# GpSimd's subtractions for the low parts of weight units: four pieces of 256 columns in place of one of 1024

## The chip, the cores and the metric

The kernel runs on the 8 cores of one Trainium2 chip. Each core has five engines with an instruction queue each: TensorE (PE; its weight loads are listed as PEld), VectorE (DVE), ScalarE (ACT), GpSimd (POOL) and SyncE (SP), which here only issues DMAs. The metric is the device time in microseconds (us) of the slowest core.

## The reference

Two transformer blocks in float32 over 512 tokens of 1024 channels. Cut to what matters here:

```python
h = rmsnorm(x, g_pre) * (1 + scale) + shift        # scale, shift, gate from silu(c) @ w_ada
proj = h @ w_in                                     # retention, sparse attention, gates
x = x + gate * rmsnorm(mixed @ w_out, g_post)
# second block
proj = rmsnorm(x, g_mix) @ w_in_2                   # conv, block attention, memory attention, gates
merged = sum(sigmoid(g_i + b_i) * (y_i @ w_br_i))   # conv, moba, mem
x = x + merged @ w_o
a, b = split(rmsnorm(x, g_ffn) @ w_up, 2)           # 1024 -> 2 * 2816
x = x + (silu(causal_dwconv3(a, ...)) * b) @ w_down
```

## The kernel before

**Split matmuls.** Every projection is made in split precision: a value is cut into a high part (rounded to the type fp32r) and a low part (value minus high). For each block of 128 input channels TensorE runs three matmuls into one bank: high by high, high by low, low by high. In the feed-forward part some panels pack two halves of the rows and need two.

**Weight units.** The weights come in 93 units of 128 partitions x 2048 columns (1 MB). A unit lands by DMA in one of up to nine raw slots (`raw_ring`). ScalarE writes its high part in two halves of 1024 columns (`high`, L1448), into a slot of `hi_ring`; the low part is made in the same two halves by `low` (L857) into `lo_ring`. The slots of the rings lie in the tensors w_hi and w_lo, and later also in a_hi and a_lo; raw slots lie in the tensors raw and arena. So in the rows, w_lo<-raw,w_hi, a_lo<-arena,a_hi and their like at L857 are all the same subtraction of 128x1024.

**Who makes the low part.** Units 0 to 27 belong to the part of the kernel that every core does for all 512 tokens; there GpSimd makes both halves. Units 28 to 92 are the "own" part, in which each core does only 64 tokens of its own and 4 before them (68 rows); there GpSimd makes half 0 and VectorE half 1, from 600 us on. That is 56 + 65 = 121 subtractions on GpSimd and 65 on VectorE. TensorE waits for `lo_ready` (GpSimd) before the first half of a unit and for `lo_dve_ready` (VectorE) before the second; SP waits for both before it refills the raw slot.

**Order.** A plan written out by hand (`make_plan`) gives beats (a token tile by a unit) and steps (transposes, attention, norms) in a fixed order; each engine walks through it in order. On VectorE the lows of coming units stand between the evacuations, norms and convolutions of the current ones, so that whatever stands ahead holds back all that is behind. GpSimd has little besides the lows: subtractions of 128x512 for the first activations (`h_low`, L1049), of 64x512 for the queries (L1065), one of 128x2048 for the keys (L1096), products of 128x512 (L1074), and one gather.

**Places of which the prediction speaks.** L1799 on VectorE is the product with `w_ada` and its sum (24 of them, 128x1024), at the start. L1852 to L1855 and L1887, L1894 on VectorE are the rotary products and copies of the first panels. L1928, L1929 and L1951 gather the gated branches of the own part (68x512). L1959 and L1965 are `convolve`: in a feed-forward group of four channel tiles, 4 TENSOR_SCALAR (L1959) and then 8 SCALAR_TENSOR_TENSOR (L1965), each 128x64, in order. L2142, L2145 and L2146 make the activation of a group and its parts. ScalarE's L1556 (the silu) waits for the last L1965, and the low half of a unit stands behind it on VectorE. A full feed-forward group uses six units: two and two for the up projections, two for the down projection.

Of the kernel before, what the change touches and what calls it, by code (L numbers as in the profile page):

```python
# [27 lines left out]
ALU = mybir.AluOpType  # L28
ACT = mybir.ActivationFunctionType
F32 = mybir.dt.float32  # L30
# [567 lines left out]
def build(nc, t_in, x1_rows, out):  # L598

    pl = make_plan()  # L600
    beats, steps, units, count = pl.beats, pl.steps, pl.units, pl.count
    NU = len(units)
    with ExitStack() as ctx:
# [31 lines left out]
        def view(start, size, pat=None, **kw):  # L635
            v = kib(arena, start, size)
            return v.rearrange(pat, **kw) if pat else v
# [79 lines left out]
        raw_ring = [halves(v) for v in (raw[:, 0], raw[:, 1], view(0, 8), view(8, 8), view(24, 8), view(32, 8))]  # L717
# [17 lines left out]
        at = 0  # L735
# [88 lines left out]
        n = 0  # L824
# [27 lines left out]
        def low(V, eng, u, half):  # L852

            eng.wait_ge(hi_ready, 2 * u + half + 1)
            z = slice(2 * half, 2 * half + 2)
            hi, lo = hi_ring[pl.w_slot[u]], lo_ring[pl.w_slot[u]]
            return V.tensor_tensor(lo[:, z].rearrange("p k n -> p (k n)"), raw_ring[pl.raw_slot[u]][:, half],  # L857
                                   hi[:, z].rearrange("p k n -> p (k n)").bitcast(F32), ALU.subtract)

        def units_of(name):  # L860
            return sorted({b["u"] for b in beats if b["name"] == name})
# [94 lines left out]
        with nc.Block() as block:  # L956
# [80 lines left out]
            def _(pool):  # L1037

                def lows(u):

                    for half in (range(2) if u < OU else (0,)):
                        low(nc.gpsimd, pool, u, half).then_inc(lo_ready, 1)
# [10 lines left out]
                for n in range(NT):  # L1053
                    h_low(n)
                low(nc.gpsimd, pool, 1, 0).then_inc(lo_ready, 1)
                h_low(NT)
                low(nc.gpsimd, pool, 1, 1).then_inc(lo_ready, 1)
                for n in range(NT + 1, 2 * NT):
                    h_low(n)
# [1260 lines left out]
```

## Time and profile before

| | |
|---|---|
| runs of the kernel before | 888.73, 898.25, 926.15 us, median 898.25 |
| profiled execution | span 891.1 us on the slowest core (877.2 to 891.1 over the 8 cores) |
| TensorE matmul busy | 755.4 us, 85% |
| VectorE busy | 557.0 us, 63% |
| ScalarE busy | 388.5 us, 44% |
| GpSimd busy | 358.4 us, 40% in 151 instructions |
| share of the last-ending chain | PE 58%, DVE 23%, issue 7%, ACT 5%, DMA 4%, POOL 2% |
| granted TensorE clock, die 0 and die 1 | 0.864 and 0.879 of full speed |

The span runs from the first to the last instruction; no time apart from the span is listed for the profiled execution. The chain that ended last is followed back from the last instruction to whatever released each step, so an engine can be busy a lot and be rarely on it. A duration in the profile includes time in which a started instruction is held up: two subtractions of one shape with durations of 1.2 and 3.4 us did the same work.

### The profile page before, as it was taken

How to read it: one execution, taken by the hardware profiler on the slowest of the kernel's cores; microseconds unless marked ns; L12 is line 12 of the kernel's file. 1: busy time of each engine (PE TensorE's matmuls, PEld its weight loads, DVE VectorE, ACT ScalarE, POOL GpSimd, SP SyncE). 2: the span in 40 equal slices, each digit the busy share in tenths (PEclk: the TensorE clock that was granted, in tenths of full speed). 3: DMA queues.
4: the chain of work that ended last, by engine and by line, in shares of the span. 5: the costliest groups of instructions: out<-in, count | busy, mean ns of one | idle time of the engine just before them, and what ended most of it. 6: DMA issues, size and time to landing. Idle time of an engine off the chain costs nothing.

```text
span 891.1 us, 10061 instructions; the slowest of 8 cores (877.2 to 891.1 us)
## 1 busy us (share of the span) xinstructions
PE 755.4 (85%) x3525; PEld 569.9 (64%) x3525; DVE 557.0 (63%) x915; ACT 388.5 (44%) x623; POOL 358.4 (40%) x151
## 2 busy tenths in 40 slices
PE   0386889888998999999999978998689987866785
PEld 0365779667776777787788866884445654544563
DVE  1888940675535645555342463429965697899996
ACT  3540110433333344532047563437465655765552
POOL 0363411442202210222035685339542574567772
PEclk9898765787898999999889999887778887868777
DMA  8993910111011101111036345375647798567830
GB/s 233 342 304 108 284 47 1 47 48 49 4 44 48 47 3 48 48 48 48 1 103 229 131 159 188 109 240 174 234 149 243 245 321 295 190 229 252 278 137 12
DMA packets 27233, 127.41 MB, mean 143 GB/s; under 512 B 3472, under 2 KB 8080, under 8 KB 16176
## 3 DMA queue, kind: packets, MB, share of 16 engines
q1 hardware_dynamic: 19808, 113.46, 38.2%
q10 hardware_dynamic: 7088, 13.03, 4.8%
q8 instruction: 29, 0.48, 0.2%
q0 software_dynamic: 288, 0.28, 0.1%
q14 instruction: 20, 0.16, 0.1%
HBM read 123.36 MB, written 2.36 MB: 141 GB/s over the span
## 4 chain that ended last, share of the span: by engine, by line
PE 58%; DVE 23%; issue 7%; ACT 5%; DMA 4%; POOL 2%; SPq 1%; ACTq 0%; DVEq 0%; POOLq 0%
PE pj L1155 32%; PE po L1402 5%; DVE arena L1959 4%; PE sc L1212 3%; DMA arena<-in_ada_t 3%; DVE arena L1799 3%; PE pt L1359 2%; PE sc L1243 2%; DVE a_lo L857 2%; ACT a_hi L1448 2%; DVE w_lo L857 1%; PE sc L1246 1%; DVE arena L1965 1%; PE po L1386 1%; PE pt L1307 1%
## 5 line engine op out<-in xcount | busy, mean ns | idle before, releaser
L857 POOL TENSOR_TENSOR w_lo<-raw,w_hi 128x1024 fp32r<-128x1024 f32 x69 | 176.3, 2566 | 402.6 <-ACT w_hi L1448 402.4
L1155 PE MATMUL pj<-w_hi,a_hi 128*128 128x512 f32 (+2 forms) x492 | 217.8, 443 | 32.6 <-DVE w_lo L857 14.9
L1155 PE MATMUL pj<-w_hi,a_lo 128*128 128x512 f32 (+2 forms) x492 | 206.2, 419 | 0.0
L1155 PE MATMUL pj<-w_lo,a_hi 128*128 128x512 f32 (+2 forms) x492 | 206.1, 419 | 0.0
L1155 PEld LDWEIGHTS pj<-w_hi,a_hi 128*128 128x128 f32 (+1 forms) x492 | 99.3, 202 | 56.5 <-DVE w_lo L857 16.5
L1155 PEld LDWEIGHTS pj<-w_hi,a_lo 128*128 128x128 f32 (+1 forms) x492 | 99.2, 202 | 26.7 <-issue 2.0
L1448 ACT ACTIVATE w_hi<-raw 128x1024 fp32r<-128x1024 f32 x82 | 83.8, 1052 | 65.5 <-PE pj L1155 62.1
L1155 PEld LDWEIGHTS pj<-w_lo,a_hi 128*128 128x128 f32 (+1 forms) x492 | 99.7, 203 | 19.5 <-issue 1.2
L857 POOL TENSOR_TENSOR a_lo<-arena,a_hi 128x1024 fp32r<-128x1024 f32 x28 | 77.0, 2752 | 48.2 <-ACT a_hi L1448 48.1
L1501 ACT ACTIVATE arena<-sc,nmax 128x512 f32<-128x512 f32 (+5 forms) x76 | 40.7, 538 | 109.1 <-PE pt L1359 51.4
L1982 DVE TENSOR_REDUCE nmax<-sc 128x1 f32<-128x512 f32 (+5 forms) x76 | 36.2, 504 | 64.1 <-PE sc L1252 56.0
L857 DVE TENSOR_TENSOR a_lo<-arena,a_hi 128x1024 fp32r<-128x1024 f32 x28 | 65.8, 2354 | 3.9 <-ACT a_hi L1448 3.5
L1402 PE MATMUL po<-arena 128*128 128x64 f32 (+2 forms) x400 | 55.0, 286 | 8.9 <-ACT arena L1587 6.8
L1402 PEld LDWEIGHTS po<-arena 128*128 128x128 f32 (+1 forms) x400 | 51.4, 199 | 13.0 <-issue 9.0
L1448 ACT ACTIVATE a_hi<-arena 128x1024 fp32r<-128x1024 f32 x56 | 56.5, 1050 | 5.3 <-PE pj L1155 2.3
L857 POOL TENSOR_TENSOR w_lo<-arena,w_hi 128x1024 fp32r<-128x1024 f32 x17 | 47.0, 2763 | 28.4 <-ACT w_hi L1448 28.4
L1155 PE MATMUL pj<-a_hi 128*68 128x512 f32 x100 | 45.8, 458 | 6.5 <-DVE a_lo L2151 6.5
L1799 DVE CUSTOM_DVE_ANT_0 arena<-arena 128x1024 f32<-128x1024 f32 x24 | 40.9, 1740 | 16.4 <-DMA arena<-in_ada_t 16.0
L1155 PE MATMUL pj<-a_lo,a_hi 128*68 128x512 f32 x100 | 44.5, 445 | 0.0
L1155 PE MATMUL pj<-a_hi,a_lo 128*68 128x512 f32 x100 | 44.1, 441 | 0.0
L857 DVE TENSOR_TENSOR w_lo<-arena,w_hi 128x1024 fp32r<-128x1024 f32 x17 | 32.8, 1932 | 15.9 <-ACT w_hi L1448 15.7
L1448 ACT ACTIVATE w_hi<-arena 128x1024 fp32r<-128x1024 f32 x34 | 34.4, 1049 | 17.1 <-PE pj L1155 10.7
(276 smaller groups left out, 1228.5 us busy)
## 6 DMA issues: line engine op xcount, KB each, us to landing
raw<-in_weights SPq DMA_DIRECT2D x48, 1024.0 KB, 5.5
arena<-in_weights SPq DMA_DIRECT2D x45, 1024.0 KB, 7.8
arena<-in_ada_t SPq DMA_DIRECT2D x12, 1024.0 KB, 10.7
arena<-in_x SPq DMA_DIRECT2D x1, 2048.0 KB, 14.0
arena<-in_cmp_w_k ACTq DMA_DIRECT2D x1, 2048.0 KB, 10.8
arena<-in_cmp_w_v ACTq DMA_DIRECT2D x1, 2048.0 KB, 18.7
arena<-in_x ACTq DMA_DIRECT2D x1, 2048.0 KB, 11.3
x_rows<-arena ACTq DMA_DIRECT2D x4, 512.0 KB, 4.0
```

The lines of the kernel that those rows point to most:

```text
L857: return V.tensor_tensor(lo[:, z].rearrange("p k n -> p (k n)"), raw_ring[pl.raw_slot[u]][:, half], hi[:, z].rearrange("p k n -> p (k n)") ...
L1155: mm = pe.matmul(dst, st[x], mv[y], start=b["first"] and i == 0 and z == 0, stop=b["last"] and i == last and z == 2)
L1212: mm = pe.matmul(dst[:, o:o + 64], w1[:, v, q, P * m:P * m + P], cmv[:, v, q].rearrange("p g n -> p (g n)"), start=q == 0, stop=q == 15)
L1243: pe.matmul(dst[:, o:o + w], q_pair[other, h, qs], k_lo[other, blk, 0:w], start=False, stop=False)
L1246: mm = pe.matmul(dst[rows, o:o + n], q[p, qs], kk[p, 0:n], start=True, stop=s["fam"] == "mem")
L1359: mm = pe.transpose(pt[:, P * b:P * b + m], prob[0:m, k % 2, o + P * jb:o + P * jb + P], ident[0:m, 0:m])
L1402: mm = pe.matmul(po[0:m, w * i:w * i + w], probT[:, k % 2, P * b:P * b + m], v[:, jb], start=jb == 0, stop=jb == nb - 1)
L1448: A(hi_ring[pl.w_slot[u]][:, 2 * half:2 * half + 2].rearrange("p k n -> p (k n)"), raw_ring[pl.raw_slot[u]][:, half], ACT.Copy).then_inc(h ...
L1501: ins = A(prob[rows, k % 2, o:o + n], sc[k % 2][rows, o:o + n], ACT.Exp, bias=nmax[rows, k % 4, i:i + 1], accum_out=rsum[rows, k % 4, i:i ...
L1799: ins = V.tensor_tensor_reduce(out=ada_t[:, s, m], in0=ada_t[:, s, m], in1=crow, scale=1.0, scalar=0.0, op0=ALU.mult, op1=ALU.add, accum_o ...
L1959: ins = V.tensor_scalar(dst[q], u[q][:, -n:], w(2, q), bias(q), ALU.mult, ALU.add)
L1982: ins = V.tensor_reduce(nmax[z, k % 4, i:i + 1], sc[k % 2][z, o:o + n], AX_X, ALU.max, negate=True)
```

## The change

`low` builds the subtraction for half a unit. On VectorE (step 1024) it stays one instruction. On GpSimd it becomes four of 256 columns, one behind the other; only the last one signals `lo_ready`, as the one instruction did.

```diff
-            return V.tensor_tensor(lo[:, z].rearrange("p k n -> p (k n)"), raw_ring[pl.raw_slot[u]][:, half],
-                                   hi[:, z].rearrange("p k n -> p (k n)").bitcast(F32), ALU.subtract)
+            to, value = lo[:, z].rearrange("p k n -> p (k n)"), raw_ring[pl.raw_slot[u]][:, half]
+            part = hi[:, z].rearrange("p k n -> p (k n)").bitcast(F32)
+            step = 256 if V is nc.gpsimd else 1024
+            for at in range(0, 1024, step):
+                ins = V.tensor_tensor(to[:, at:at + step], value[:, at:at + step], part[:, at:at + step], ALU.subtract)
+            return ins
```

The wait for `hi_ready` stays once in front, no other engine's program changes, and no instruction changes its place. GpSimd's 121 lows become 484 instructions.

## Rows read from the trace of the kernel before

**Rows 1.** The page: busy us, share of the span and instructions of each engine.
```profile
PE 755.4 (85%) x3525; PEld 569.9 (64%) x3525; DVE 557.0 (63%) x915; ACT 388.5 (44%) x623; POOL 358.4 (40%) x151
```
**Rows 2.** Stages: from:to, length, busy us by engine (instructions), granted clock, DMA share, GB/s.
```profile
700.00:770.00 70.00, 60.93 (x242) 36.72 (x241) 59.55 (x46) 42.72 (x54) 44.67 (x17) 0.78 0.82 276
770.00:891.00 121.00, 86.07 (x330) 61.31 (x328) 109.60 (x128) 62.72 (x72) 74.30 (x27) 0.76 0.54 183
```
**Rows 3.** Waits of TensorE: who for whom, us in total, times, longest.
```profile
PE pj L1155 <- DVE w_lo L857: 14.9, 3, 6.4
...
PE sc L1146 <- DVE a_hi L2146: 10.2, 3, 5.4
PE pj L1155 <- DVE a_lo L2151: 8.9, 3, 4.6
PE pt L1298 <- DVE arena L1965: 6.8, 1, 6.8
...
PE pt L1307 <- DVE arena L2099: 4.4, 1, 4.4
```
**Rows 4.** Groups of GpSimd by shape: count, busy us, mean ns of one, idle before.
```profile
L1096 POOL TENSOR_TENSOR a_lo<-arena,a_lo 128x2048 fp32r<-128x2048 f32 x1 | 4.5, 4528 | 0.0
```
**Rows 5.** Timeline of GpSimd, 58 to 71 us: start, us, instruction.
```profile
61.72 3.78 POOL L1049 TENSOR_TENSOR a_lo<-arena,a_hi 128x512 fp32r<-128x512 f32 x3
```
**Rows 6.** Timeline of VectorE in a feed-forward group.
```profile
831.61 3.01 DVE L857 TENSOR_TENSOR a_lo<-arena,a_hi 128x1024 fp32r<-128x1024 f32 x1 [0.32 <-ACT a_hi L1448]
...
835.07 6.71 DVE L1959 TENSOR_SCALAR arena<-arena,cols 128x64 f32<-128x64 f32 x4
841.81 1.78 DVE L1965 SCALAR_TENSOR_TENSOR arena<-arena,cols 128x64 f32<-128x64 f32 x8
843.63 1.22 DVE L857 TENSOR_TENSOR w_lo<-raw,w_hi 128x1024 fp32r<-128x1024 f32 x1
```
**Rows 7.** Timeline of GpSimd in the same group.
```profile
833.50 3.38 POOL L857 TENSOR_TENSOR w_lo<-raw,w_hi 128x1024 fp32r<-128x1024 f32 x1
836.83 2.38 POOL L857 TENSOR_TENSOR a_lo<-arena,a_hi 128x1024 fp32r<-128x1024 f32 x1
839.16 2.34 POOL L857 TENSOR_TENSOR w_lo<-arena,w_hi 128x1024 fp32r<-128x1024 f32 x1
846.16 3.20 POOL L857 TENSOR_TENSOR a_lo<-arena,a_hi 128x1024 fp32r<-128x1024 f32 x1 [4.66 <-ACT a_hi L1448]
```
**Rows 8.** Timeline of TensorE in the same group.
```profile
844.91 0.69 PE L1155 MATMUL pj<-w_hi,a_hi 128*68 128x512 f32 x1 [5.99 <-DVE w_lo L857]
```
**Rows 9.** Timeline of VectorE, 607 to 612 us.
```profile
608.67 3.40 DVE L857 TENSOR_TENSOR a_lo<-arena,a_hi 128x1024 fp32r<-128x1024 f32 x1
```
**Rows 10.** Timeline of GpSimd, 607 to 612 us.
```profile
607.62 3.37 POOL L857 TENSOR_TENSOR a_lo<-arena,a_hi 128x1024 fp32r<-128x1024 f32 x1
```
**Rows 11.** All L1959 from 600 us: duration ns min/median/max.
```profile
L1959 DVE TENSOR_SCALAR arena<-arena,cols x26: 302/1851/2427, 625.8 to 877.5; 128x64 f32<-128x64 f32 x22, 128x68 f32<-128x68 f32 x4
```
**Rows 12.** The chain that ended last, in the first 125 us: start, us, what.
```profile
35.75 3.27 DVE arena L1799
...
79.01 2.28 DVE arena L1855
...
107.43 3.31 DVE arena L1799
```
**Rows 13.** Timeline of VectorE, 712 to 750 us.
```profile
728.19 6.60 DVE L857 TENSOR_TENSOR a_lo<-arena,a_hi 128x1024 fp32r<-128x1024 f32 x2
```
**Rows 14.** Timeline of VectorE near the end.
```profile
871.00 2.20 DVE L2145 CAST a_hi<-arena 128x256 fp32r<-128x256 f32 x1
...
873.24 2.44 DVE L2146 TENSOR_TENSOR a_hi<-arena,a_hi 128x256 fp32r<-128x256 f32 x1
```
**Rows 15.** GpSimd's lows from 600 to 866 us (62 of them), busy.
```profile
sum 266.00, POOL 169.14; mean POOL 42.28
```

## The prediction

> **What bounds the kernel now.** I read the page first: TensorE is busy for 85% of the span, GpSimd for 40% [rows 1]. Then the stages: before 600 us TensorE has few gaps, and late in the kernel the picture turns: VectorE is busy 59.55 of 70 us and 109.60 of 121, while TensorE has gaps and a granted clock of 0.76 to 0.78 [rows 2]. The waits say that TensorE's gaps end with VectorE: 14.9 us for its half of a weight unit, 10.2 for L2146, 8.9 for L2151, 6.8 for L1965 [rows 3]. Then I looked at why VectorE is late. Four TENSOR_SCALAR of 128x64 take 6.71 us, though the shortest of this kind is 0.302 and the median 1.851 [rows 6, 11]. Laid beside GpSimd, they end where GpSimd's lows end: the low of 833.50 ends at 836.88, the next at 839.2, the last at 841.50, and L1965 starts at 841.81 [rows 6, 7]. GpSimd's lows are not slowed by these: 836.83 to 839.16 is 2.33. A low of VectorE takes 1.22 us alone and 3.40 against a running low of GpSimd, and GpSimd's 3.37 in place of 2.34 when one of VectorE's is ahead of it [rows 6, 7, 9, 10]. So the two engines take turns on something they share; a turn lasts one instruction, and after a turn the other gets the next one. That is what the change touches: the length of GpSimd's turn.
>
> **What a low costs in pieces.** Back to back, 128x512 takes 3.78/3 = 1.26 us [rows 5] and 128x1024 takes 2.33 [rows 7]; the slope is 1.07/512 = 2.09 ns a column, the rest 0.19 us an instruction. The one of 128x2048 took 4.53, and 0.19 + 4.28 = 4.47 fits [rows 4]. So 256 columns take 0.19 + 0.535 = 0.73 us, four take 2.90, and a low is 0.57 longer. Bounds: nothing extra (2.33/4 = 0.58 a piece) below; above, a piece as long as 512 columns (1.26), hence 5.04 a low. I take 0.73, since three sizes lie on one line. 121 lows are 69 us more of GpSimd's time, to 427 of 891. Before 600 us this is hidden in GpSimd's idle time. The Trainium skill ("GPSIMD Engine Reference", Instruction dispatch) gives tens of cycles for the dispatch of an instruction; at the 1.2 GHz of its table that is an estimate of under 0.08 us a piece and 0.25 a low, and the sum would be kinder to GpSimd by 0.3 us a low.
>
> **What VectorE gains.** An operation that meets a running low waits up to 3.40 - 1.22 = 2.18 us now, and at most one piece, 0.54 to 0.73, then. But it meets more of them: small operations get one turn after each piece, so n of them in a row against a GpSimd with work take 0.73 n, until GpSimd runs dry.
>
> **The sum, on the chain that ended last**, by stage:
> 1. Start to 131 us. L1799 at 35.75 (3.27 in place of 1.14) loses 2.1 us to one turn, pieces cost 0.6: -1.5, of which small ones behind it give 0.9 back. Another L1799 held up 15 us later gives the same, less 0.57 for a low that stands in the way of the first activations. I take -1 up to 60 us. Then L1855 at 79.01 (2.28), L1799 at 107.43 (3.31) and two more places like them lose 2 to 4.3 us each with their neighbours; TensorE waits for three of the four (4.4 the longest) [rows 3, 12]; three small operations in turn with pieces lose 0.5 each. -1.6, -2.6, -1.2 and -0.6: -6.
> 2. 131 to 600 us: 0. TensorE is kept busy and lows are ready early. At 512 to 526 us, where units last only half as long, GpSimd's four lows are 2.3 us longer and VectorE's products shorter by about as much.
> 3. 600 to 640 us: each unit now costs GpSimd 3.34 (3.37 less what overlaps the next [rows 10]) and then 2.90 + 1.0 = 3.9, so its half 0 comes later, by up to 2.7 us at the fourth unit; but VectorE gets through five lows in 1.7 each in place of 3.4, and the product and convolution behind them, for the last of which TensorE waits 6.8 us [rows 3], start over 5 us earlier. Laid out unit by unit, TensorE is 2.5 ahead at the end. -2.5, and -1 up to 700 us.
> 4. 700 to 770 us: the two lows at 728.19 take 6.60 [rows 13]; with 1.7 each (and L1929, held up likewise, shorter by 1 to 2) VectorE gains 3 to 5 us in each of three places, 13 in all, but TensorE waits only 8.9 there [rows 3]. Half of that: -4.
> 5. 770 to 868 us. A group lasts 23.3 us (between its first L1959 and that of the next, the first at 835.07 [rows 6]). The low at 831.61 shortens by 1.4. The 12 operations of the convolution now last 8.5 (835.07 to 843.6), since GpSimd has two and a half lows left and then runs dry [rows 6, 7]; with pieces they last 12 x 0.73 = 8.8, as GpSimd has 14 pieces left; the low behind, which ends TensorE's 5.99 us of waiting [rows 8], pays one more piece. -1.4 + 0.3 + 0.5 = -0.6 a group, four groups: -2. One group (785 to 797 us) is hit earlier, in L2145, L2146 and a low: -3.
> 6. 868 us to the end: L2145 and L2146 take 2.20 and 2.44 in place of 0.3 and 0.42 us where free [rows 14]; TensorE waits for them. With a piece each, -2.5.
>
> Together -22. Against it stands GpSimd's load. From 600 to 866 us its 62 lows are busy 169 of 266 us [rows 15]; pieces add 35, and up to 38 more if every low of VectorE cuts in (23 of the possible 61 are in the 169: 169 - 62 x 2.35): 204 to 242, 77 to 91%. In a fixed order of work such a load shows up as waits for half 0, so I strike half of terms 3 to 5 (12.5): +6, and 2 for units on which SP refills later. That leaves -14 on a span of 891.1. The runs' median is 898.25, 7 above that span (one run, 888.73, is below it); I put the change on the median: 884.
>
> **The rivals.**
> *GpSimd becomes the bound (slower).* If it is never idle in a feed-forward group, the group lasts 6 x (2.90 + 0.99) + about 1 for the small turns = 24.3 us in place of 23.3. With term 3 alone (8 units by 0.56, +4.5), 17 lows by 0.57 from 700 to 770 (+9.7) and 5 groups (+5) it is +19: 917. For it speaks the 91%; against it the 4.66 us that GpSimd idles in each group [rows 7], and that TensorE is behind by 6 us exactly when its low comes. It decides once that idle time is gone: pieces of over 0.85 us do that.
> *A wash.* The turns only change hands, since what is shared is as full as before, and each of VectorE's many small operations now pays a piece: gains of 6 at the start and end, losses of as much in between: 898, at most 5 off.
> *All that is lost comes back (faster).* If several small operations fit into one gap between pieces, the convolutions fall from 8.5 to 4 us, 5 times (-22), with terms 1, 4 and 6 whole: about -32, 866. Against it: in 6.71 us exactly one went through at each of GpSimd's ends.
> *It does nothing.* If GpSimd kept its turn through the four pieces, VectorE would wait as before and lows would be 0.57 longer: 900 to 905.
>
> **How the numbers follow.** Chances: the forecast 0.43, faster rival 0.19, wash 0.18, does nothing 0.06, GpSimd as the bound 0.14. 884 is the likeliest one's, with 874 to 892 for its own range (half to one and a half times its gain). The range to hold the time 8 times in 10 reaches from 864, which takes in the faster rival, to 906, which takes in the two about zero. Faster by over 2% (under 880, about what a measurement of this kernel can tell from no change) holds the faster rival and a third of the forecast: 0.34; slower by over 2% the GpSimd rival: 0.13; the rest 0.53.
>
> **What would show it.** 484 pieces of L857 on GpSimd at 0.73 us where free; VectorE's L857 near 1.8 where it was 3.4; four L1959 in about 2.9 us and the eight L1965 in 5 to 6 rather than 1.78; the group at 22 to 23 us; TensorE's wait for L2146 down by half; GpSimd's idle time after 600 us down by 35 to 70 us. It is wrong if L1965 stays at 1.8 with L1959 at 3 (faster rival), if TensorE waits for GpSimd's lows after 600 us in tens of us (slower rival), or if L1959 stays at 6.7.

## The result and the profile after

The changed kernel takes 865.69 us (median of four runs, 861.16 to 869.99) against 893.49 for the kernel before in the same rounds: a ratio of 0.970, 95% interval 0.966 to 0.974. It is faster by 27.8 us, where 14 were forecast; 865.69 lies in the range of 864 to 906, 18 us below the predicted 884; 5 of these 18 are the kernel before, whose median the prediction had as 898.25. Some runs of either kernel come out some per cent longer, with the cores of a die at a lower granted clock: the ratios leave them out, the medians do not. In the changed program's code every line number behind `low` is 4 higher (L857 is L861, L1959 is L1963, L1965 is L1969, L2146 is L2150).

The page of the changed kernel: its span, the busy time by engine, the chain that ended last by engine, and the most frequent form of GpSimd's lows (busy us, mean ns, idle before).

```profile
span 860.1 us, 10424 instructions; the slowest of 8 cores (844.9 to 860.1 us)
PE 735.5 (86%) x3525; PEld 550.3 (64%) x3525; DVE 496.2 (58%) x915; ACT 389.5 (45%) x623; POOL 462.1 (54%) x514
PE 49%; POOL 24%; DVE 14%; ACT 4%; DMA 4%; issue 4%; SPq 1%; ACTq 0%; DVEq 0%; POOLq 0%
L861 POOL TENSOR_TENSOR w_lo<-raw,w_hi 128x256 fp32r<-128x256 f32 x276 | 227.2, 857 | 346.7 <-ACT w_hi L1452 346.6
```

Against [rows 1], VectorE is busy 61 us less and GpSimd 104 us more, on a span 31 us shorter. GpSimd's share of the chain went from 2% to 24%, and VectorE's from 23% to 14%.

The stages of [rows 2] after the change, on its slowest core (length, busy us and instructions of TensorE, weight loads, VectorE, ScalarE, GpSimd, granted clock, DMA share, GB/s):

```profile
700.00:770.00 70.00, 56.13 (x234) 33.81 (x232) 55.80 (x67) 44.64 (x56) 70.00 (x77) 0.93 0.83 294
770.00:860.00 90.00, 64.04 (x258) 42.76 (x258) 77.00 (x92) 48.17 (x55) 79.80 (x83) 0.88 0.52 178
```

From 700 to 770 us GpSimd has no idle time left, where it was busy 44.67 of 70. TensorE's waits from 770 us on (who for whom, us in total, times, longest), the counterpart of [rows 3]:

```profile
PE pj L1159 <- DVE w_lo L861: 7.4, 3, 2.9
PE pj L1150 <- POOL a_lo L861: 6.1, 3, 2.9
PE sc L1150 <- DVE a_hi L2150: 4.4, 2, 2.6
PE sc L1150 <- POOL a_lo L861: 1.4, 2, 0.8
PE pj L1159 <- POOL w_lo L861: 1.3, 2, 0.7
```

VectorE's half of a unit costs TensorE 7.4 us where it was 14.9, and the activation (L2150) 4.4 where L2146 was 10.2. New are waits for GpSimd's lows: from 600 us on TensorE waits for them for 23.7 us in all, where the kernel before has 0.5. The two largest of them from 600 to 860 us:

```profile
PE pj L1150 <- POOL a_lo L861: 7.7, 4, 2.9
PE pj L1159 <- POOL a_lo L861: 7.0, 6, 2.2
```

Rows of feed-forward groups, on VectorE and then on GpSimd (start, us, engine, line), to be laid beside [rows 6, 7]:

```profile
782.73 2.97 DVE L1963 TENSOR_SCALAR arena<-arena,cols 128x64 f32<-128x64 f32 x4
785.73 5.53 DVE L1969 SCALAR_TENSOR_TENSOR arena<-arena,cols 128x64 f32<-128x64 f32 x8
791.29 1.65 DVE L861 TENSOR_TENSOR w_lo<-arena,w_hi 128x1024 fp32r<-128x1024 f32 x1
```
```profile
783.51 2.81 POOL L861 TENSOR_TENSOR a_lo<-arena,a_hi 128x256 fp32r<-128x256 f32 x4
837.29 5.76 POOL L861 TENSOR_TENSOR w_lo<-raw,w_hi 128x256 fp32r<-128x256 f32 x4
```

The twelve small operations take 8.5 us, 0.71 each: one goes through at every end of a piece, whether it is an L1963 or an L1969, and a piece takes 0.70. Before, the first four took 6.71 us and the last eight 1.78. A low of VectorE takes 1.65 against running pieces where it took 3.40 [rows 9]. GpSimd pays for it: 5.76 us for a low when three of VectorE's (837.45 to 842.47) come in between its pieces.

### The profile page after: what moved, and what is told of

The parts are those of the page before. It is cut to its first block, busy times and chain, and to the rows that moved or that the text cites. A ratio compares the mean times of both kernels' runs of the same rounds, so it can differ in the third digit from the quotient of the medians.

```text
span 860.1 us, 10424 instructions; the slowest of 8 cores (844.9 to 860.1 us)
## 1 busy us (share of the span) xinstructions
PE 735.5 (86%) x3525; PEld 550.3 (64%) x3525; DVE 496.2 (58%) x915; ACT 389.5 (45%) x623; POOL 462.1 (54%) x514
## 4 chain that ended last, share of the span: by engine, by line
PE 49%; POOL 24%; DVE 14%; ACT 4%; DMA 4%; issue 4%; SPq 1%; ACTq 0%; DVEq 0%; POOLq 0%
PE pj L1159 24%; POOL w_lo L861 12%; POOL a_lo L861 11%; PE po L1406 5%; PE sc L1216 3%; DMA arena<-in_ada_t 3%; DVE arena L1803 3%; PE sc L1247 2%; PE pt L1363 2%; PE po L1390 2%; PE po L1388 1%; PE sc L1246 1%; DMA arena<-x_rows,small 1%; PE sc L1256 1%; PE sc L1229 1%
## 5 line engine op out<-in xcount | busy, mean ns | idle before, releaser
L861 POOL TENSOR_TENSOR w_lo<-raw,w_hi 128x256 fp32r<-128x256 f32 x276 | 227.2, 857 | 346.7 <-ACT w_hi L1452 346.6
L1159 PE MATMUL pj<-w_lo,a_hi 128*128 128x512 f32 (+2 forms) x492 | 202.5, 412 | 0.0
L1159 PE MATMUL pj<-w_hi,a_lo 128*128 128x512 f32 (+2 forms) x492 | 202.2, 411 | 0.0
L861 POOL TENSOR_TENSOR a_lo<-arena,a_hi 128x256 fp32r<-128x256 f32 x112 | 100.8, 931 | 8.6 <-ACT a_hi L1452 8.6
L861 POOL TENSOR_TENSOR w_lo<-arena,w_hi 128x256 fp32r<-128x256 f32 x68 | 67.5, 1023 | 8.0 <-ACT w_hi L1452 8.0
L861 DVE TENSOR_TENSOR a_lo<-arena,a_hi 128x1024 fp32r<-128x1024 f32 x28 | 45.6, 1630 | 5.9 <-ACT a_hi L1452 5.6
L1159 PE MATMUL pj<-a_hi 128*68 128x512 f32 x100 | 41.0, 410 | 8.0 <-POOL a_lo L861 7.0
L1803 DVE CUSTOM_DVE_ANT_0 arena<-arena 128x1024 f32<-128x1024 f32 x24 | 37.5, 1599 | 16.6 <-DMA arena<-in_ada_t 16.3
L1159 PE MATMUL pj<-a_lo,a_hi 128*68 128x512 f32 x100 | 40.2, 402 | 0.0
L1159 PE MATMUL pj<-a_hi,a_lo 128*68 128x512 f32 x100 | 40.0, 400 | 0.0
L861 DVE TENSOR_TENSOR w_lo<-arena,w_hi 128x1024 fp32r<-128x1024 f32 x17 | 27.5, 1615 | 15.1 <-ACT w_hi L1452 14.8
## 6 DMA issues: line engine op xcount, KB each, us to landing
arena<-in_x SPq DMA_DIRECT2D x1, 2048.0 KB, 14.3
```

Source lines behind the costliest of these rows:

```text
L861: ins = V.tensor_tensor(to[:, at:at + step], value[:, at:at + step], part[:, at:at + step], ALU.subtract)
L1159: mm = pe.matmul(dst, st[x], mv[y], start=b["first"] and i == 0 and z == 0, stop=b["last"] and i == last and z == 2)
L1803: ins = V.tensor_tensor_reduce(out=ada_t[:, s, m], in0=ada_t[:, s, m], in1=crow, scale=1.0, scalar=0.0, op0=ALU.mult, op1=ALU.add, accum_o ...
```

## The experiments

Ratios are to the kernel before, timed in the same rounds. "Own" units are those that each core makes for itself (`u >= OU`; nearly all of those after 540 us), "shared" ones the others. GpSimd has 65 lows in own units and 56 in shared ones. `V` is the engine, `step` the piece. The edits are made to the changed kernel, but e4 and e10 are the kernel before, and e11, e12 and e16 write `low` anew with the same pieces in the shared units. Runs of different sets of rounds are compared by their ratios.

**1 to 4. Which part of the program gains, and which size.**

```diff
-            step = 256 if V is nc.gpsimd else 1024
+            step = 256 if V is nc.gpsimd and u >= OU else 1024     # e1
+            step = 256 if V is nc.gpsimd and u < OU else 1024      # e2
+            step = 512 if V is nc.gpsimd else 1024                 # e3
+            (the kernel before, unchanged)                         # e4
```

> Pieces of 256 columns only for GpSimd's 65 lows of the own part (units from 28 on); the 56 of the shared part stay whole. If the gain is made of two separate ones, this keeps what comes after 544 us: the first convolution comes 1 us earlier against the gather ahead of it, the stage from there to the first L2145 of the feed-forward part is 9 us shorter, the rest 5: ratio about 0.98. The last L1799 stays at 106 us. If what the changed kernel gained between 156 and 477 us (8 us in the median of the cores) belongs to the pieces of the shared part, this run has none of it; if it is the clock, it can come or not.

> Pieces only for GpSimd's 56 lows of the shared part. Theory of two separate gains: the last L1799 at 100.5 us (6 earlier), GpSimd's keys at 148, then nothing more of its own: 7 to 8 us, ratio 0.991. If the turns on VectorE in the attention part count too, 477 us moves by 15 and the ratio is 0.983.

> Two pieces of 512 in every low of GpSimd. A low is 0.19 us longer than whole (2.52), a turn 1.26. If the length of the turn is all, the gain is some 60% of that of 256 (turns of 2.18, 1.07 and 0.54 us lost): ratio 0.98. If GpSimd's load is by now what bounds the part after 600 us (its busy share there was 100% from 700 to 770 us), 512 does as well as 256 or better: 0.965 to 0.97. If small operations paying one piece each were the cost, the four L1963 would last 4 to 5 us and the eight L1969 under 4.

> The kernel before, unchanged, for a second trace of its stages and the spread of its clock. Ratio 1.00 within 0.6%. If the granted clock of the stages 600 to 770 us (0.73 to 0.79 on the slowest core, 0.83 to 0.97 on core 2) belongs to the kernel, it is low again on most cores; if it is a matter of the execution, it moves from core to core.

| kernel | us | ratio, 95% interval |
|---|---|---|
| before, in these rounds | 880.47 | |
| e1, own units | 865.09 | 0.987, 0.979 to 0.995 |
| e2, shared units | 874.0 | 0.992, 0.989 to 0.995 |
| e3, 512 columns | 866.01 | 0.984, 0.981 to 0.986 |
| e4, before as it was | 881.26 | 1.001, 1.000 to 1.002 |

Both parts gain by themselves. The own part's 15 us say that the late part, where GpSimd is loaded most, is not a wash. Turns of 512 columns keep over half of the gain, and most of it in the own part: from the gather on, e3 takes 322.8 us and e1 320.0, where e4 takes 335.6 (sums of the stages' medians over the cores). The product of e1 and e2 is 0.979, while the whole change gave 0.970. That gap became a question of its own (13 to 15). (e1's interval is wide; its medians alone would give 0.983.)

**5 to 8. The change again, GpSimd's load halved, VectorE's lows cut too, and a mix of sizes.**

```diff
-            step = 256 if V is nc.gpsimd else 1024
-            for at in range(0, 1024, step):
+            for at in ((0, 768) if V is nc.gpsimd and u >= OU else range(0, 1024, step)):   # e6
+            step = 256 if V is nc.gpsimd or u >= OU else 1024                               # e7
+            step = (256 if u < OU else 512) if V is nc.gpsimd else 1024                     # e8
```

> The changed kernel, unchanged, in the company of runs of the kernel before on this chip. The kernel before had a clock of 0.84 to 0.89 in its first trace and 0.90 to 0.91 in its second, and was 880 us then, not 893. If a part of the 27 us is the clock of the first comparison, the ratio here is the product of the two halves, 0.987 x 0.992 = 0.979, some 862 us; if the changed kernel gains more with both halves than they do alone, it is 0.970 again.

> The changed kernel, but in the own part GpSimd leaves out the two middle pieces of each low (columns 256 to 767 of its half stay without a low part), so its load there is halved with the turns as long as before. If GpSimd's load bounds the part after 600 us in the changed kernel, this is 10 us or more faster than the changed kernel (ratio 0.967 or less); if VectorE and TensorE bound it and GpSimd only fills its time, less than 3 us (0.976).

> As the changed kernel, and VectorE's own lows in pieces of 256 too. Then each of VectorE's pieces waits for one of GpSimd's: a low of VectorE takes 4 x 0.7 = 2.9 us in place of 1.7, one of GpSimd 4 x (0.73 + 0.1) in place of up to 3.8. If VectorE is the later one, the kernel loses 5 to 15 us against the changed one (ratio 0.985 to 0.995); if GpSimd is, it gains up to 5 (0.973).

> 256 columns in the shared part, 512 in the own part. If GpSimd's load costs the own part about what the shorter turn gives there, this is as good as the changed kernel or 1 to 4 us better (ratio 0.975 to 0.98). If shorter turns win, it is 2 to 4 us worse.

| kernel | us | ratio, 95% interval |
|---|---|---|
| before, in these rounds | 896.2 | |
| e5, the change again | 868.75 | 0.967, 0.957 to 0.976 |
| e6, half of GpSimd's own work | 824.39 | 0.923, 0.915 to 0.930 |
| e7, VectorE in pieces too | 888.32 | 0.991, 0.985 to 0.998 |
| e8, 256 shared, 512 own | 871.7 | 0.970, 0.957 to 0.982 |

e5 repeats the result. e6 leaves columns 256 to 767 of GpSimd's half of each own unit without a low part, and shows that GpSimd's load matters: the kernel is 44 us faster than with them. e7 is the sharpest test of the turns. It gives VectorE's lows the length that the change gave GpSimd's, and loses 20 of the 27 us, because a low of VectorE now waits for its turn four times. VectorE's lows whose slots lie in a_lo and arena, in the changed kernel (28 whole ones) and in e7 (112 pieces):

```profile
L861 DVE TENSOR_TENSOR a_lo<-arena,a_hi 128x1024 fp32r<-128x1024 f32 x28 | 45.6, 1630 | 5.9 <-ACT a_hi L1452 5.6
```
```profile
L861 DVE TENSOR_TENSOR a_lo<-arena,a_hi 128x256 fp32r<-128x256 f32 x112 | 67.9, 666 | 3.9 <-ACT a_hi L1452 3.4
```

The same work takes 67.9 us in place of 45.6. Two lows of e7, the first with GpSimd idle and the second against its pieces:

```profile
813.05 1.43 DVE L861 TENSOR_TENSOR w_lo<-arena,w_hi 128x256 fp32r<-128x256 f32 x4
820.86 3.49 DVE L861 TENSOR_TENSOR w_lo<-arena,w_hi 128x256 fp32r<-128x256 f32 x4
```

Four instructions instead of one cost 0.2 us a low when free (1.43 against 1.22), and 1.8 us against pieces (3.49 against 1.65). So most of the loss is in the turns. Here turns should be short on the engine that isn't waited for, and long on the one that is. e8 doesn't differ measurably from e5.

**9 to 12. What load costs, and a better use of it.** e9 leaves out one piece of four in own units and keeps the turn (those columns have no low part); e10 is the kernel before with only the first 512 of GpSimd's 1024 columns in own units; e11 and e12 do all the work, but hand 256 or 512 of GpSimd's columns in own units to VectorE, which then does them in one instruction ahead of its own half (TensorE waits for VectorE one quarter of the unit earlier).

```diff
+            for at in ((0, 256, 768) if V is nc.gpsimd and u >= OU else range(0, 1024, step)):   # e9
+            n = 512 if V is nc.gpsimd and u >= OU else 1024           # e10, one instruction, [:, 0:n]
+            split = 768 if u >= OU else 1024                          # e11; 512 in e12
+            if V is nc.gpsimd:
+                todo = [(half, at, at + 256) for at in range(0, split if half == 0 else 1024, 256)]
+            else:
+                todo = ([(0, split, 1024)] if split < 1024 else []) + [(1, 0, 1024)]
...
-                        if (b["unit_first"] or packed) and q == 2:
+                        if (b["unit_first"] or packed) and q in ((1, 2) if b["u"] >= OU else (2,)):
```

> The changed kernel, but GpSimd leaves out the third piece (columns 512 to 767) of each of its lows in the own part: its load there is 3 x 0.73 = 2.2 us a low, about that of the whole instruction before (2.35), with the short turn. Against the kernel before it shows the turn alone, against the changed kernel the load alone. With half of the pieces left out the kernel gained some 45 us on the changed one; if that is the load, one piece gives 15 to 25 us (ratio 0.94 to 0.95). If it was rather the first 0.7 us after which the load no longer counts, this is within 5 us of the half.

> The kernel before, but in the own part GpSimd subtracts only the first 512 of its 1024 columns, in one instruction of 1.26 us. Turn and load are halved together. If before the change the length of the turn was what cost, and the load not, this gains as much as pieces of 512 gave the own part (8 to 12 us, ratio 0.987 to 0.99); if the load was a bound there already, 25 us or more (0.97).

> All the work is done, but moved: in the own part GpSimd makes columns 0 to 767 of its half in three pieces, VectorE the last 256 in an instruction of its own (0.27 us of columns and a turn of up to 0.54) ahead of its own half. GpSimd's load falls by 0.73 + 0 to 1 us a unit, VectorE's rises by 0.3 to 0.9. If GpSimd is the bound of the changed kernel, it is 5 to 15 us faster than that (ratio 0.95 to 0.96); if VectorE is as near, no gain or a loss (0.97 to 0.98).

> As the one before, with 512 columns moved to VectorE and 512 left to GpSimd in two pieces. VectorE then subtracts 1536 columns a unit, 1.6 us and two turns of waiting. Both engines are then near 3 us a unit; by the sum of what each holds (VectorE's columns take half as long as GpSimd's) it is 0 to 8 us better than the quarter; if VectorE's waits decide, 5 us worse.

| kernel | us | ratio, 95% interval |
|---|---|---|
| before, in these rounds | 881.98 | |
| e9, three pieces of four | 839.37 | 0.952, 0.949 to 0.955 |
| e10, before with half the work | 830.62 | 0.941, 0.937 to 0.945 |
| e11, 256 columns moved | 854.01 | 0.970, 0.966 to 0.974 |
| e12, 512 columns moved | 843.93 | 0.958, 0.955 to 0.961 |

e10 gains 51 us where 8 to 12 were expected of a shorter turn alone. It also takes 65 x 1.08 = 70 us of work from GpSimd; by its expectation, 25 us or more say that this load was a bound before the change already. e11 is no faster than the change (0.970), against an expectation of 5 to 15 us: VectorE has one more instruction a unit there, which may take back what GpSimd saves; no run parts the two. e12 computes everything and beats both kernels, by 38 us the one before. The stretch from 700 to 770 us of e9, then of e12:

```profile
700.00:770.00 70.00, 59.02 (x255) 38.31 (x254) 53.45 (x71) 49.03 (x60) 56.19 (x60) 0.90 0.91 318
```
```profile
700.00:770.00 70.00, 56.34 (x256) 36.92 (x254) 62.32 (x90) 50.93 (x62) 40.65 (x40) 0.95 0.92 314
```

In e12 GpSimd is busy 40.65 of 70 us and VectorE 62.32: the work has gone from an engine that does a column in 2.09 ns to one that does it in about 1.2 (1.22 us for 1024). What TensorE waits for in e12 from 700 us on is VectorE alone (`a_lo`, `w_lo`, `a_hi`; 11.5 us the largest), so its bound has come back to where it was, at a shorter time.

**13 to 16. Do the parts add, and do short turns still pay with spare time on GpSimd?** e13 is the change a third time, e14 and e15 repeat e1 and e2 beside it, and e16 is e12 with GpSimd's own 512 columns in one instruction:

```diff
-                todo = [(half, at, at + 256) for at in range(0, split if half == 0 else 1024, 256)]
+                todo = [(half, at, at + (256 if u < OU else 512)) for at in range(0, split if half == 0 else 1024, 256 if u < OU else 512)]
```

> The changed kernel as it is, a third time, beside each of its parts on one chip. If the parts only add, its ratio is the product of those of e14 and e15 on this chip, within 0.004 (0.979 if they repeat those of e1 and e2). If they help one another, it is lower than the product by 0.008 or more. If the rest of its gain belongs to the chip, its ratio goes with the time of the kernel before: about 0.98 where that takes 880 us, 0.97 or less where it takes 893 or more.

> Pieces of 256 columns in the own units only (those that are not shared among the cores), 1024 in the shared ones, as in e1. 0.987 if the part has one worth everywhere; below 0.98 if it is worth more on a chip that grants less clock.

> Pieces of 256 columns in the shared units only, 1024 in the own ones, as in e2. 0.992 if the part has one worth everywhere; below 0.988 if it is worth more on a chip that grants less clock.

> As e12 (in the own units GpSimd makes 512 columns and VectorE the other 1536), but GpSimd's 512 columns in one instruction of 1.26 us in place of two of 0.70; the shared units are in pieces of 256 as there. GpSimd is idle for 29 of 70 us in e12, so a load of 0.14 us less a low is worth nothing; what is left is the length of a turn, 0.55 us longer for each of VectorE's operations that meets one. If turns still pay there, this is 3 to 8 us slower than e12's ratio (0.958), so 0.962 to 0.967. If VectorE's own work bounds that version, they are equal, 0.956 to 0.960.

| kernel | us | ratio, 95% interval |
|---|---|---|
| before, in these rounds | 881.63 | |
| e13, the change | 859.58 (852.86 to 885.91) | 0.975 from the medians, 0.971 from its runs of 852.86 and 858.82 us; no interval |
| e14, own units | 863.21 | 0.981, 0.977 to 0.985 |
| e15, shared units | 873.87 | 0.992, 0.990 to 0.995 |
| e16, e12 with turns of 512 | 850.21 | 0.965, 0.963 to 0.967 |

The parts add: 0.981 x 0.992 = 0.973, and the whole gives 0.971 to 0.975. So they don't help one another; the 0.979 of the first four rests on e1's 0.987, whose interval holds 0.981. By its ratios the change is worth the same each time, 0.970, 0.967 and 0.971. The medians, 22 us here and 27 to 28 in the other two sets of rounds, don't show that its gain depends on the chip. e16 is 6 us slower than e12, in the middle of the 3 to 8 expected: short turns pay for themselves even where GpSimd has spare time, and there by their length alone.

## Why the prediction was right in its mechanism and short in its size

**The mechanism stands.** Most of the signs that it named are in the trace: 484 pieces, VectorE's half against pieces in 1.65 us ("near 1.8"), four L1963 in 2.97 us ("about 2.9"), eight L1969 in 5.53 ("5 to 6"), one small operation per piece, L2150's wait down by more than half (10.2 to 4.4).

Two signs were missed, both on GpSimd's load. Its idle time after 600 us fell by 87 us (117.1 to 29.9) where 35 to 70 were said. And TensorE waits 23.7 us for its lows, "tens of us", which the prediction had named as a sign of being wrong; the kernel gained all the same, since its waits for VectorE from 600 us on fell by more, from 49.4 to 17.6 us.

**The groups did not all become shorter.** The prediction took one group, of 23.3 us, for all. The times between the first L1959 (L1963) of a group and that of the next, on the slowest core of each trace:

| kernel | us between groups | sum |
|---|---|---|
| before | 21.2, 19.7, 23.3, 23.5, 18.7 | 106.3 |
| after | 16.8, 22.0, 22.9, 23.8, 16.6 | 102.1 |
| e9, three pieces of four | 15.0, 20.5, 20.5, 20.5, 14.3 | 90.8 |

The middle three of the kernel before begin and end with the first two rows here, those of the changed kernel with the last two:

```profile
792.09 0.98 DVE L1959 TENSOR_SCALAR arena<-arena,cols 128x64 f32<-128x64 f32 x4
858.53 6.76 DVE L1959 TENSOR_SCALAR arena<-arena,cols 128x64 f32<-128x64 f32 x4
760.70 2.96 DVE L1963 TENSOR_SCALAR arena<-arena,cols 128x64 f32<-128x64 f32 x4
829.40 2.40 DVE L1963 TENSOR_SCALAR arena<-arena,cols 128x64 f32<-128x64 f32 x4
```

They grew by 2.2 us together (by 0.9 in the median of the eight cores), with GpSimd never idle in them on this core; the first and the last group gave back 6.5. What terms 5 and 6 gained came mostly through these two, and not by 0.6 in every group.

**The piece: 0.70 us, taken as 0.73.** Four free pieces took 2.80 in place of 2.90, so a low costs 0.46 more and not 0.57. The Trainium skill ("GPSIMD Engine Reference", Instruction dispatch) gives tens of cycles for a dispatch, from which the prediction made an estimate of 0.25 us a low; the trace, with 0.15 for each of three more instructions, stands nearer to the prediction's own rows.

**By stage.** Medians over the eight cores, in us (taken over seven shorter stages and added up, so that they differ by up to 1 us from medians of the stages shown). Pair A are the traces of the two kernels first shown; pair B are e4 and e13, from rounds in which the kernel before takes 880 to 882. The last column is what the prediction counted after its strike; its 2 us for later refills, which it gave to no stage, stand in the second row.

| stage, bounded by | A before, after | B before, after | change A, B | terms, before the strike | after it |
|---|---|---|---|---|---|
| start to the keys' low (L1096) | 155.1, 147.5 | 153.9, 148.3 | -7.6, -5.6 | 1: -7 | -7 |
| to the gather (L1092) | 388.0, 381.8 | 384.2, 380.0 | -6.2, -4.2 | 2: 0 | +2 |
| to the first L2145 | 233.1, 219.4 | 231.0, 217.1 | -13.7, -13.9 | 3, 4: -7.5 | -3.75 |
| to the end | 106.3, 101.4 | 104.6, 102.0 | -4.9, -2.6 | 5, 6: -7.5 | -5 |

The stages' medians sum to -32.4 and -26.3; the slowest core's span fell by 31.0 and 20.2.

**The step that failed is the one from VectorE's gain to TensorE's in terms 3 and 4, and the strike made on top of it.** VectorE's own gain there was right: 5 us in term 3 and 13 in term 4, 18 together. Term 4 then said "TensorE waits only 8.9 there. Half of that: -4". The stretch from the first convolution to the first L2145, core 2, in the second trace of the kernel before (e4) and in e13:

```profile
616.50:770.90 154.40, 121.06 (x578) 71.93 (x578) 122.72 (x137) 92.81 (x130) 85.50 (x33) 0.91 0.73 246
```
```profile
606.50:749.00 142.50, 124.31 (x597) 71.84 (x596) 104.34 (x137) 93.95 (x131) 122.80 (x134) 0.95 0.79 275
```

VectorE is busy 18.4 us less for the same 137 instructions, and the stretch is 11.9 us shorter. So about 12 of the 18 came through, where terms 3 and 4 counted 7.5 and the strike left 3.75. (TensorE's idle time fell from 33.3 to 18.2 us, but the second trace holds 19 more of its matmuls, so a part of that is records.) The main waits of TensorE there before, on that core:

```profile
PE pj L1155 <- DVE a_lo L2151: 10.7, 3, 5.6
PE pt L1298 <- DVE arena L1965: 8.9, 1, 8.9
PE pj L1146 <- DVE w_lo L857: 2.9, 1, 2.9
PE sc L1246 <- DVE arena L2113: 2.9, 1, 2.9
PE sc L1327 <- DVE gp L1929: 2.2, 1, 2.2
```

and after:

```profile
PE pj L1159 <- POOL a_lo L861: 4.7, 4, 2.2
PE pt L1302 <- DVE arena L1969: 3.1, 1, 3.1
PE sc L1250 <- DVE arena L2117: 2.0, 1, 2.0
PE pj L1150 <- POOL a_lo L861: 1.6, 1, 1.6
PE pj L1159 <- POOL w_lo L861: 1.3, 2, 0.7
PE pj L1159 <- DVE a_lo L2155: 1.0, 1, 1.0
```

The five waits for VectorE, 27.6 us, became 6.1 us of the same ones, and GpSimd's lows ask 7.6 back. The prediction read the waits on one core, the slowest, whose TensorE had a granted clock of 0.73 to 0.79 from 600 to 770 us. There it worked longer (136.3 us in the same stretch, against 121.1) and waited less: 8.9, 6.8 and 3.2 us were the largest waits, with none for L1929. Core 2 of that same trace, with a clock of 0.91, has 10.7, 7.4, 3.0, 2.2 and 2.1 us, close to the rows above.

**The strike was right in kind.** Half of terms 3 to 5 (6 us) was taken off for GpSimd's load. e9 prices that load: 65 pieces of 0.70 are 45 us of GpSimd's time, and leaving them out moves the ratio from 0.971 or 0.975 to 0.952, 17 to 20 us, so about 0.4 us for each. By this price (an estimate, as if it were the same for the first microsecond and the last, and as if the turns of the pieces left out cost nothing) the 65 x 0.46 = 30 us that pieces add to own lows cost 11 to 13 us. Own pieces gained 15 and 18 in e1 and e14 all the same, so by this estimate the short turns themselves are worth 26 to 31 us there, where terms 3 to 6 counted 15. Both were set too low, the gain by more.

**Term 2 was not 0.** In the shared part the change and e2 and e15 gain where e1 and e14 don't. From the keys' low to GpSimd's first product (L1074) it takes 317.8 us in e4 and 318.0 in e14, and 313.8 in e15 and 313.1 in e13. One wait goes with them: TensorE's for ScalarE's copies of the probabilities is 2.7 us shorter from 130 to 300 us, here on the slowest cores of e4 and e15 (e14 has 7.2 too, and e13 4.5):

```profile
PE po L1402 <- ACT arena L1587: 7.2, 4, 1.9
```
```profile
PE po L1406 <- ACT arena L1591: 4.5, 4, 1.9
```

What in the chain ahead of these copies a low held back was not followed further. "TensorE is kept busy" was true of the whole stretch and hid these places.

**Terms 5 and 6 were set too high**, by 2.6 to 4.9 us. In the last full group L2149 and L2150 took 0.37 and 0.83 us where [rows 14] had 2.20 and 2.44, more than the 2.5 us counted, but TensorE then waited for GpSimd: the wait of 2.9 us for `a_lo` (L1150) in the waits shown from 770 us on has its place in the last 35 us.

**The rivals.** GpSimd as the bound was right in its condition (its idle time in a group, 4.66 us [rows 7], is gone on the slowest core, and it is a quarter of the chain) and nearly right for the middle groups: with a piece of 0.70 its sum reads 6 x (2.80 + 0.99) + 1 = 23.7 us, and they took 22.9 on average, against 22.2 before and 20.5 in e9 with a piece of four left out. It was wrong on the whole kernel, since the gains before the groups and in the first and last of them are larger. No run tests its "pieces of over 0.85 us". The fast rival gave the right time, 866, by a wrong way: it needs several small operations in one gap between pieces, and exactly one went through. A wash and "does nothing" fell with e1 and e2. The forecast's own range was also put down wrong: half to one and a half times its gain of 14.25 is 877 to 891, and not 874 to 892.

**What stays open.** Why the kernel before takes 12 to 15 us more in the median of two sets of rounds. It need not be the chip: e5 to e8 and e13 to e16 bear the same chip number and differ by 15 us. The traces differ in granted clock. The kernel before, 130 to 300 us, core 1, in the trace first shown and in e4:

```profile
130.00:300.00 170.00, 156.62 (x758) 127.75 (x758) 86.65 (x212) 52.50 (x113) 36.20 (x18) 0.78 0.10 32
```
```profile
130.00:300.00 170.00, 153.62 (x794) 123.84 (x793) 90.25 (x223) 56.24 (x120) 41.26 (x20) 0.87 0.09 32
```

The changed kernel had 0.84 to 0.92 in this stretch on the cores of its first trace and of e13. No run tells whether its different rhythm earns it that clock, or whether these were different executions, nor how much of the first 28 us is clock.

## What to carry to other kernels

Where two engines take turns on something, look at who is waited for. Here it paid to keep that engine's instructions long, and to cut those of the other one, even at 0.15 us an instruction. Then ask whether the engine that was cut should have the work at all; here moving half of its columns to the faster engine was worth another 11 to 15 us (0.971 or 0.975 to 0.958). When a stall of one engine goes, read the waits behind it on several cores, at the clock that most of them have, and not on the slowest one alone.

## What the runs showed of the hardware

In these traces a turn is one instruction, whether of 64 columns or of 1024. A 128x64 operation of VectorE that takes 0.22 to 0.30 us free takes one piece, 0.71 us, when GpSimd has pieces waiting, and twelve in a row take twelve pieces. The Trainium skill ("SBUF — State Buffer", Who interferes with whom) says of the pair of ports that VectorE and GpSimd share that whoever issues first has it for the whole instruction; the sentence is on instructions of VectorE in a mode with two ports. The trace agrees, for L1963 and L1969 as for VectorE's subtractions (whatever their mode), and shows besides that neither engine is passed over: VectorE's low takes 1.65 against pieces, which is its 1.22 and at most one piece, and in e7 its quarter of a low takes 0.67 us on average where four free ones together take 1.43.

GpSimd's subtraction cost 0.70 us for 256 columns, 1.26 for 512, 2.34 for 1024 and 4.53 for 2048. The line of the prediction (0.19 us and 2.09 ns a column) puts 256 columns at 0.73 and 2048 at 4.47, so it is a little too high at the short end and too low at the long one.
